# Column and row groups at the scan's end, squares added on VectorE, and six more pairs of the input projection as seven quarter products

## What was changed

The twelve blocks of the spatial and pooled arms become six pairs in seven quarter products ahead of the twelve gate pairs; the two blocks of k and v stay whole. Their Gelu or copy now reads the sums of quarter products two blocks at a time, the memory norm and the scores of the attention move in between and behind the pairs. VectorE adds the eight squared tiles of x to two before TensorE sums them, and adds the first six squared tiles of the feed-forward's output to two. At the scan's end the sums per head run as four column groups of 32, and the spreads as four row groups of 16 rows, with the scaled head matrices, the inverse roots and the output steps laid out for it.

```diff
@@ -374,9 +374,10 @@
         SCALED_FROM = 6
         CHAINED = (1, 3, 5) + tuple(range(SCALED_FROM, F2))
         TIGHT = {7: (0, 0), 5: (0, 1), 4: (0, 2), 3: (0, 3), 6: (1, 0), 2: (1, 1), 1: (1, 2)}
-        GATES = 12
+        ARM_PAIRS, GATES = 6, 12
+        IN_PAIRS = ARM_PAIRS + GATES
         SEVEN, n_pairs, n_groups, n_sums = {}, 0, 0, 0
-        for name, y, sums in (("gate", Seven(FIRST["in"] + 18, P, [4], (0, 2), TIGHT, 0, GATES, 0, True), 1),
+        for name, y, sums in (("gate", Seven(FIRST["in"] + 6, P, [4], (2, 0), TIGHT, 0, IN_PAIRS, 0, True), 1),
                               ("upq", Seven(FIRST["up"], P, [4], (3, 0), WIDE_UP, UH // 2, FF // 2, -UH, True), 1),
                               ("down", Seven(FIRST["down"], P, [4] * 4, (4, 0), SPLIT, 0, 4, 0, True), 4),
...
@@ -607,7 +608,8 @@
 
         def scaled_heads(n):
 
-            return (arena[:, head_at + n * P:head_at + (n + 1) * P] if n < 6 else rs[:, (n - 6) * P:(n - 5) * P])[0:16, :]
+            at = head_at + n // 4 * P
+            return arena[head_rows(n), at:at + P]
         heads_by_gain = arena[:, tmp_at + KT * P:tmp_at + KT * P + KT * 16].rearrange("p (n h) -> p n h", n=KT)
 
...
@@ -779,26 +781,29 @@
                 mm(gps(beside(14 + n)), same_head, hnp[:, n, 0:L]).then_inc(head_mm, 1)
             chunk_tensor(pe, mm, lambda n: value_block(n, n - 5, (ev["rw_v"], GB + n)))
 
-            def first_outputs(j, part, freed, g0, slices):
+            def first_outputs(j, part, freed, g0, groups):
                 b = FIRST["rw_o"] + j
                 if g0 == 0:
                     arrived(pe, b)
-                for k in range(KT):
+                for g in range(groups):
                     if j == 0:
-                        pe.wait_ge(gated, g0 + k // slices + 1)
-                    last = mm(ps[:, j, part], ring[:, b % RING, k * P:(k + 1) * P], xo[:, k, part],
-                              k == 0, k == KT - 1)
+                        pe.wait_ge(gated, g0 + g + 1)
+                    for k in range(KT):
+                        if k % 4 * groups // 4 != g:
+                            continue
+                        last = mm(ps[:, j, part], ring[:, b % RING, k * P:(k + 1) * P], xo[:, k, part],
+                                  k == 0, k == KT - 1)
                 if freed:
                     last.then_inc(used, 1)
             y_dve.wait(pe, "gated_b")
-            first_outputs(0, PART_A, False, 0, 2)
+            first_outputs(0, PART_A, False, 0, 4)
             y_act.wait(pe, "inv_b")
             for n in range(KT):
-                last = mm(ps[:, 5, n * TB:(n + 1) * TB], scaled_heads(n), s16a[0:16, PART_B])
+                last = mm(ps[:, 4 + n % 4, n // 4 * TB:(n // 4 + 1) * TB], scaled_heads(n), s16a[head_rows(n), PART_B])
             last.then_inc(y_pe.sem, 1)
-            first_outputs(1, PART_A, False, 0, 2)
+            first_outputs(1, PART_A, False, 0, 4)
             for j in range(2):
-                first_outputs(j, PART_B, True, 4, 4)
+                first_outputs(j, PART_B, True, 4, 2)
             pe.sem_inc(ev["rw_o"], GB)
             seven_products(pe, mm, "rw_o")
...
@@ -1117,9 +1122,10 @@
                     pe.wait_ge(o_copied, NC - 1)
                 mm(ps[:, BANK_A[i], 0:2 * TA], const("centre"), r_y[:, 2 * i:2 * i + 2, PART_A]).then_inc(y_pe.sem, 1)
 
-            def spread_a(i):
-                for n in (2 * i, 2 * i + 1):
-                    last = mm(ps[:, SPREAD_A[i], (n % 2) * TA:(n % 2 + 1) * TA], scaled_heads(n), s16a[0:16, PART_A])
+            def spread_a(half):
+                for n in range(4 * half, 4 * half + 4):
+                    last = mm(ps[:, SPREAD_A[n % 4], half * TA:(half + 1) * TA], scaled_heads(n),
+                              s16a[head_rows(n), PART_A])
                 last.then_inc(y_pe.sem, 1)
 
...
@@ -1216,23 +1222,19 @@
             recall(4)
             y_act.wait(pe, "squared_a", 4)
             for n in range(KT):
-                last = mm(ps[0:16, 7, 0:TA], const("to_head")[:, n * 16:(n + 1) * 16], y_sq[:, n, PART_A],
-                          n == 0, n == KT - 1)
+                last = mm(ps[head_rows(n, 32), 7, 0:TA], to_heads(n), y_sq[:, n, PART_A], n < 4, n >= 4)
             last.then_inc(y_pe.sem, 1)
             solve(4)
             answer(4)
             y_act.wait(pe, "inv_a")
             spread_a(0)
+            spread_a(1)
             pe.wait_ge(o_copied, NC)
             mm(ps[:, 0, :], const("centre"), r_y[:, :, PART_B]).then_inc(y_pe.sem, 1)
-            spread_a(1)
             y_act.wait(pe, "squared_b")
             for n in range(KT):
-                last = mm(ps[0:16, 4, 0:TB], const("to_head")[:, n * 16:(n + 1) * 16], y_sq[:, n, PART_B],
-                          n == 0, n == KT - 1)
+                last = mm(ps[head_rows(n, 32), 4, 0:TB], to_heads(n), y_sq[:, n, PART_B], n < 4, n >= 4)
             last.then_inc(y_pe.sem, 1)
-            spread_a(2)
-            spread_a(3)
 
         def keep_busy(pe, mm, n):
...
@@ -1668,17 +1670,19 @@
             def gate(name, src, part, ns):
                 tt(kkn[:, ns, part], src, gg[:, ns, part], ALU.mult).then_inc(y_dve.sem, 1)
 
-            def outputs(src, part, ns):
-                link(tt(kkn[:, ns, part], kkn[:, ns, part], src, ALU.mult))
-                tt(xo[:, ns, part], kkn[:, ns, part], rkv[:, ns, part], ALU.add).then_inc(gated, 1)
+            def outputs(src, part, ns, groups=False):
+                y, more, to = [x.rearrange("p (h g) t -> p g h t", g=4)[:, ns, :, part] if groups else x[:, ns, part]
+                               for x in (kkn, rkv, xo)]
+                link(tt(y, y, src, ALU.mult))
+                tt(to, y, more, ALU.add).then_inc(gated, 1)
 
             def gate_a(i):
                 y_act.wait(dve, "squared_a", i + 1)
                 gate("a", ps[:, BANK_A[i], 0:2 * TA].rearrange("p (n t) -> p n t", n=2), PART_A, slice(2 * i, 2 * i + 2))
 
             def outputs_a(i):
-                y_pe.wait(dve, f"spread_a{i}")
-                outputs(ps[:, SPREAD_A[i], 0:2 * TA].rearrange("p (n t) -> p n t", n=2), PART_A, slice(2 * i, 2 * i + 2))
+                y_pe.wait(dve, "spread_a", 2)
+                outputs(ps[:, SPREAD_A[i], 0:2 * TA].rearrange("p (n t) -> p n t", n=2), PART_A, slice(i, KT, 4))
             chunk_vector(dve, link, v, tt, cpv, gate_a, bonus)
             outputs_a(0)
...
@@ -1688,8 +1692,8 @@
             outputs_a(3)
             y_pe.wait(dve, "spread_b")
             for i in range(2):
-                outputs(ps[:, 5, 4 * TB * i:4 * TB * (i + 1)].rearrange("p (n t) -> p n t", n=4), PART_B,
-                        slice(4 * i, 4 * i + 4))
+                outputs(ps[:, 4 + 2 * i:6 + 2 * i, 0:2 * TB].rearrange("p g (h t) -> p g h t", h=2), PART_B,
+                        slice(2 * i, 2 * i + 2), True)
 
             def add_to_res(name, i):
...
@@ -2123,28 +2127,31 @@
             pe.sem_inc(ev["qfirst"], GB)
             pe.sem_inc(ev["qkvs"], GB)
             tiles("qfirst", FIRST["in"], 1, hu, S, bank0=4, norm=lambda k: pe.wait_ge(x_scaled, k // 2 + 1))
-            pe.wait_ge(sqd, 1)
+            tiles("qfirst", FIRST["in"] + 1, 1, hu, S, j0=1, bank0=4)
+            arms_dve.wait(pe, "x_added")
             pe.wait_ge(ld_c, 16)
-            total(0, sq, KT, S, "in")
-            tiles("qfirst", FIRST["in"] + 1, 3, hu, S, j0=1, bank0=4)
+            total(0, sq, 2, S, "in")
+            tiles("qfirst", FIRST["in"] + 2, 2, hu, S, j0=2, bank0=4)
             pe.wait_ge(rooted, 1)
-            tiles("qkvs", FIRST["in"] + 4, 14, h, S, norm=(0, 1))
-
-            pe.wait_ge(ev["qfirst"], GB + 4)
-            pe.wait_ge(mem_added, 1)
-            pe.wait_ge(ld_rest, 32)
-            pe.wait_ge(ev["qkvs"], GB + 11)
-            mm(ps[:, 2, 0:S], const("mean"), y1[:, 0, :]).then_inc(summed, 1)
+            tiles("qkvs", FIRST["in"] + 4, 2, h, S, norm=(0, 1))
+            for i in range(ARM_PAIRS):
+                if i == 1:
+                    pe.wait_ge(ev["qkvs"], GB + 2)
+                if i == 4:
+                    pe.wait_ge(ev["qfirst"], GB + 4)
+                    pe.wait_ge(mem_added, 1)
+                    pe.wait_ge(ld_rest, 32)
+                    mm(ps[:, 4, 0:S], const("mean"), y1[:, 0, :]).then_inc(summed, 1)
+                seven_products(pe, mm, "gate", only=i)
+
+            pe.wait_ge(rooted, 2)
             for t in range(4):
                 for kv in range(2):
                     r = slice(64 * kv, 64 * kv + 64)
                     last = mm(ps[:, 4 + 2 * kv + t // 2, (t % 2) * 256:(t % 2) * 256 + 256],
                               qkv[r, t, P:S], qkv[r, 4, :])
             last.then_inc(at_s, 1)
-            pe.wait_ge(ev["qkvs"], GB + 14)
-            for i in range(4):
-                if i == 1:
-                    pe.wait_ge(rooted, 2)
+            for i in range(ARM_PAIRS, ARM_PAIRS + 4):
                 seven_products(pe, mm, "gate", only=i)
 
```

(142 more changed lines are left out.)

## The computation

```python
def first_block(x, mem, ...):
    h = rmsnorm(x, g_norm[l, 0])
    q, k, v, su, sv, pc, gate = split_columns(h @ w_in[l])   # 512,128,128,512,512,512,3072 columns
    ya = window_sink_attention(q, k, v, attn_sinks[l])
    yb = spatial_gating(su, sv, g_sgu[l], w_spatial[l], b_spatial[l])   # gelu of su and sv
    yc = multiscale_pool(pc, w_pool[l], pool_scale[l])
    ...
    yf = jnp.square(jax.nn.relu(hf @ w_up[l])) @ w_down[l]
    x = x + rmsnorm(yf, g_norm[l, 5])

def rwkv7_time_mix(x, ...):                                  # 16 heads of 64
    _, y = lax.scan(step, S0, seq)
    mu = jnp.mean(y, axis=-1, keepdims=True)                 # per head
    var = jnp.mean(jnp.square(y - mu), axis=-1, keepdims=True)
    y = ((y - mu) * lax.rsqrt(var + GN_EPS)).reshape(bsz, L, C) * lnx_g + lnx_b
    y = (y + bonus.reshape(bsz, L, C))
    return (y * g) @ w_o, v_first
```

## The kernel as it stood

| | |
|---|---|
| median of 3 runs | 1377.07 us (1376.55 to 1379.73) |
| profiled execution | 1376.94 us, span in the trace 1375.1 us |
| TensorE matmul busy | 1351.7 us, 98% of the span |
| VectorE busy | 907.4 us, 66% |
| ScalarE busy | 350.4 us, 25% |
| chain that ended last | 88% TensorE, 7% VectorE, 2% ScalarE |
| DMA | 190.72 MB, 139 GB/s mean; 343 to 352 GB/s in the first 40 us |

### One profiled run, no edit

How to read it: one execution, slowest core, us unless ns; L and a number is a source line. 1 busy time by engine, 2 the same in 40 slices (tenths; PEclk the granted TensorE clock), 3 DMA queues, 4 the chain that set the end, 5 groups by cost and what they waited for, 6 DMA issues and landing times.

```text
span 1375.1 us, 29241 instructions
## 1 busy us (share of the span) xinstructions
PE 1351.7 (98%) x12204; PEld 1264.3 (92%) x12204; DVE 907.4 (66%) x1838; ACT 350.4 (25%) x810; POOL 28.5 (2%) x34
## 2 busy tenths in 40 slices
PE   9999999999999999999999999999999999999997
PEld 7899888999999997888897999999999779999997
DVE  2278441337885446768753789996676666999964
ACT  1135202332000022242233233331111433334311
POOL 0140000000002000000000000000000000000000
PEclk9999999999999999999999999999999999999999
DMA  9433344146444441331000344444544114444452
GB/s 371 169 138 145 118 153 161 70 169 222 161 177 160 178 153 62 110 136 63 3 4 9 131 146 154 154 174 164 185 153 169 61 50 151 154 168 170 172 183 76
DMA packets 57134, 190.72 MB, mean 139 GB/s; under 512 B 9233, under 2 KB 11537, under 8 KB 56753
## 3 DMA queue, kind: packets, MB, share of 16 engines
q1 hardware_dynamic: 50768, 180.93, 36.4%
q10 hardware_dynamic: 6240, 7.97, 1.8%
HBM read 187.82 MB, written 1.05 MB: 137 GB/s over the span
## 4 chain that ended last, share of the span: by engine, by line
PE 88%; DVE 7%; ACT 2%; issue 1%; DMA 0%; DVEq 0%; ACTq 0%; PEldq 0%
PE ps L2076 71%; PE ps L898 16%; PE ps L990 2%; DVE arena L1849 1%; DMA arena<-in_x_t 0%; DVE arena L949 0%; DVE arena L947 0%; DVE arena L952 0%; DVE arena L1837 0%; DVE arena L1654 0%; ACT arena L1458 0%; ACT arena L2431 0%; DVE arena L950 0%; DVE arena L958 0%; DVE arena L957 0%
## 5 line engine op out<-in xcount | busy, mean ns | idle before, releaser
L2076 PE MATMUL ps<-arena,ring 128*128 128x128 f32 (+6 forms) x3680 | 614.9, 318 | 3.0 <-DMA ring<-in_stream 1.5
L2076 PEld LDWEIGHTS ps<-arena,ring 128*128 128x128 f32 x3680 | 539.9, 191 | 50.4 <-issue 6.1
L2076 PE MATMUL ps<-arena 128*128 128x128 f32 (+11 forms) x4710 | 451.5, 265 | 6.1 <-ACT arena L1458 2.2
L2076 PEld LDWEIGHTS ps<-arena 128*128 128x128 f32 (+3 forms) x4710 | 410.8, 171 | 24.6 <-issue 10.3
L947 DVE TENSOR_TENSOR arena<-ring 128x512 f32<-128x512 f32 x120 | 82.6, 689 | 127.9 <-PE ps L2076 95.1
L898 PE MATMUL ps<-arena 128*128 128x136 f32 (+1 forms) x1216 | 151.0, 277 | 0.0
L898 PEld LDWEIGHTS ps<-arena 128*128 128x128 f32 x1216 | 144.2, 190 | 0.1
L921 ACT COPY arena<-ps 128x136 f32<-128x136 f32 (+2 forms) x92 | 24.6, 267 | 375.4 <-PE ps L2076 314.4
L898 PE MATMUL ps<-arena,ring 128*128 128x136 f32 (+1 forms) x912 | 116.4, 277 | 0.9 <-DVE arena L960 0.9
L898 PEld LDWEIGHTS ps<-arena,ring 128*128 128x128 f32 x912 | 110.0, 190 | 1.8 <-DVE arena L960 1.3
L1849 DVE SCALAR_TENSOR_TENSOR arena<-arena,cols 128x271 f32<-128x271 f32 (+3 forms) x176 | 82.8, 491 | 10.0 <-ACT arena L1423 6.8
(11 more groups left out here) (290 smaller groups left out, 950.8 us busy)
## 6 DMA issues: line engine op xcount, KB each, us to landing
ring<-in_stream SPq DMA_DIRECT2D x342, 512.0 KB, 3.8
consts<-in_consts ACTq DMA_DIRECT2D x1, 1420.0 KB, 12.1
arena<-in_mem_t ACTq DMA_DIRECT2D x1, 1024.0 KB, 6.8
res<-in_x_t ACTq DMA_DIRECT2D x1, 1024.0 KB, 17.1
out_t<-arena SPq DMA_DIRECT2D x4, 256.0 KB, 2.5
arena<-in_x_t ACTq DMA_DIRECT2D x3, 256.0 KB, 5.5
arena<-in_g ACTq DMA_DIRECT2D x1, 640.0 KB, 5.7
arena<-in_w ACTq DMA_DIRECT2D x2, 256.0 KB, 4.6
```

The lines of the kernel that those rows point to most:

```text
L2076: return nc.tensor.matmul(out, lhs, rhs, start=start, stop=stop)
```

## Expected

TensorE was taken to set the time wherever the change acts. Savings of 4.0 + 2.7 + 1.7 + 4.1 less 1 us of waits gave 11.5 us: from 1377.07 to 1366 us, between 1363 and 1371.

## Measured

The kernel now needs 0.78% less time.

The changed kernel takes 1366.92 us (median of 4 runs, 1366.39 to 1367.19) against 1377.18 us (4 runs): a ratio of 0.9922, 95% interval 0.9904 to 0.9939, or 10.3 us less.

A forecast was written before the change was run, and what follows sets the result against it.

The forecast's parts named there:

- the scan's end: Sums per head in column groups and spreads in row groups, heads' sum 0.8 us: stretch ending at 758.91 about 4.1 us shorter.
- the squares of x: Input projection: the squares' sum of 16 records (3.62 us) shrinks to 4, saving 2.7 us; TensorE starts its next blocks earlier.
- the six pairs: Input projection: six pairs at 6.25 us replace twelve whole blocks at 6.92 us per two, saving about 4.0 us.
- The squares of the feed-forward's output: First feed-forward's end: four more mean products of 0.43 us go, saving 1.7 us.
- the allowance of 1 us for new waits: Input projection: 1 us lost, as VectorE gets about 4.5 us more work a pair plus memory norm, before the attention softmax.
- The way to the other side: VectorE late at each arm pair behind small loads and memory norm; stage loses 13 us or more, about 1380 us; slower 0.02.

## Review

### Why the prediction was right

The forecast was a gain of 11 us, to 1366 us; measured were 1366.92 us from 1377.18. The main cause of the gain: TensorE does less in places where it is the engine that ends last (it has 88% of the chain that ended last before, 86% after), so most of its shorter work counts. Undone one part at a time, the scan's end costs 3.9 us (1370.84 us without its column and row groups), the squares of x 2.4 us (1369.29 us with eight products again), the six pairs of the spatial and pooled arms (arm pairs) 1.35 us (1368.27 us with their twelve blocks whole). The squares of the feed-forward's output were not undone alone; the two traces put them at 1.71 us (TensorE 4.01 us ahead behind the gate pairs, 5.72 us behind that sum). Together 9.4 us of the measured 10.3, or 8.8 with the 1.8 us that the traces show for the squares of x; the 95% interval of the gain, 8.4 to 13.2 us, holds both.

- **The scan's end was to give about 4.1 us: right.** The forecast took the cost of a grouped sum from one that the kernel already had (1.12 us for 16 records of 272 columns) and put the heads' sum at 0.8 us. In the trace it fell from 2.92 us, start to start, to 0.84 (16 records of 208 columns each). From the heads' sum to the start of the last 56 output records it was 16.31 us before, 12.18 us after and 16.31 us again with that part undone. VectorE's output steps limit the first output block, as forecast: TensorE waits 0.15 us for them twice. The Trainium skill, in TensorEngine Tiling (Array Packing), section Theoretical Speedup, gives up to four times for a small dimension of at most 32; the trace shows 3.5 times for this sum (2.92 over 0.84).
- **The squares of x were to give 2.7 us: 2.4 us by the run with that part undone, of which the traces show 1.8 us.** Of the sum's 3.62 us on TensorE, 1.03 us remain. With eight products again TensorE is 1.80 us later at the first block's end and 2.79 us later in the scan, where both kernels have the same instructions; no run shows why the distance grows there.
- **The squares of the feed-forward's output were to give 1.7 us: right,** 1.71 us in the traces.
- **The six pairs were to give 4.0 us: nearly right in their own stretch (3.8 us), wrong in sum.** In the trace the arm pairs run at 6.25 us each, the spacing forecast from the gate pairs, where two whole blocks took 6.92 us. But only 1.35 us is left of it in the time (1.30 us at the end of the gate pairs in the traces). The forecast also took 4.5 us of VectorE's time for a pair; where VectorE goes from one pair's sums to the next without a gap it took 3.99 us (67.12 to 71.11).
- **The mis-sized term was the allowance of 1 us for new waits.** From the first gate pair to the end of the twelfth took 79.08 us before and 80.93 us after, 1.85 us more; the third gate pair starts its second group of products 8.02 us after the second pair did, instead of 6.25. The reason is one step in VectorE's order: the memory's multiplication by its inverse root waits 3.93 us for ScalarE and takes 2.29 us, and the sums of two arm pairs, the attention's mask and maximum and the first gate pair's sums all stand behind it. With that step moved behind the second gate pair's sums (and two small fills behind the sixth arm pair's) the wait was gone (6.25 us) and the kernel took 1364.73 us, 2.2 us less. Against the run with whole blocks (1368.27 us) the six pairs are then worth 3.5 us, nearly the forecast 4.0.
- **The way to the other side did not come.** The forecast priced it at over 2 us of waiting in every arm pair. VectorE did wait, 9.57 us up to 38.03 for the small loads, but the weight sums of the first two pairs were made before that, and the arm pairs kept 6.25 us to within 0.1. Where x came earlier, TensorE did wait for weight sums, once, at the fifth arm pair: with the memory's multiplication moved it started that pair's second group at 55.52, 1.29 us behind the first instead of 0.89. What the forecast named, the memory norm in front of quarter sums, is what cost the 1.8 us, once and a few pairs later.

The profiled execution of the full change got its second half of x late: VectorE's step on it waited for the load until 8.56, and TensorE went on at 9.31, where the profile before has 8.81 and those of the four kernels with a part undone or moved 8.69 to 8.85. Hardly any of the moved step's 2.2 us is owed to that. The kernel with the moved step is 0.57 us ahead up to the fourth arm pair (48.35 against 48.92), waits at the fifth, is 0.13 us ahead at the sixth (61.87 against 62.00) and 2.00 us ahead at the end of the twelfth gate pair (148.32 against 150.32).

What stays open: the squares of the feed-forward's output were not undone alone, and why the scan takes up to 1 us more or less in kernels that are the same there is not shown.

### What to carry to other kernels

Price a shorter TensorE stretch at its start-to-start spacing where TensorE is never waiting, and expect most of it; then look at what the sums for it put in front of the engine that feeds the next stage. A step whose result is needed late (here the normed memory) should not stand, with its own wait for a third engine, in front of steps that free TensorE's banks: 2.29 us of work behind a wait of 3.93 us cost about 1.8 us at one place, and the same work nothing at another. A cost taken from a like operation already in the trace (the grouped sum) was good to 0.04 us.

### What the runs showed of the hardware

Additions on VectorE and on GpSimd that run side by side took longer, on both. In the changed kernel GpSimd adds the squares of the memory while VectorE sums weights; GpSimd's row, then VectorE's:

```profile
45.17 5.32 POOL L2870 TENSOR_TENSOR arena<-arena 128x1024 f32<-128x1024 f32 x3 [44.72 <-ACT arena L2425]
```

```profile
44.78 0.69 DVE L954 TENSOR_TENSOR arena<-arena,ring 128x512 f32<-128x512 f32 x1
45.38 2.84 DVE L955 TENSOR_TENSOR arena<-ring 128x512 f32<-128x512 f32 x1
48.15 1.75 DVE L957 TENSOR_TENSOR arena<-ring,arena 128x512 f32<-128x512 f32 x1
49.83 2.81 DVE L2637 TENSOR_TENSOR arena<-arena,cols 128x2048 f32<-128x2048 f32 x1
```

The weight sums of 0.69 us took 2.84 and 1.75 us, and the multiplication of the memory by its gain 2.81 us where the variant with the moved step has 2.28. Before, GpSimd's three additions fell where VectorE had nothing to do and took 4.49 us, and 4.51 us with the twelve blocks whole, where VectorE was idle too; here they took 5.32. The some 3.7 us that VectorE lost hardly reached TensorE in this trace (under 0.1 us at the fifth arm pair). In the kernel with the moved step, where TensorE came there earlier, it had to wait for the weight sums that follow (0.40 us late); whether these would have been in time without GpSimd's additions no run shows. The Trainium skill says it in SBUF — State Buffer, section Who interferes with whom: a VectorE instruction with two inputs in SBUF contends with a GpSimd instruction that reads SBUF. These rows agree; no run here tells which of the two waits for which.
